# Gate and linear matrices of an expert as one transfer each, with a renumbered contraction index

**Profile.** The page is one execution under the profiler, slowest core; times in us unless marked ns, Lnnn a source line. Parts: engine busy times, 40 slices in busy tenths (PEclk is TensorE's granted clock), DMA queues, the critical chain, the costliest instruction groups (busy, mean ns, idle before and its releaser), DMA issues. The chain is left out here.

```text
span 2272.3 us, 31838 instructions
## 1 busy us (share of the span) xinstructions
PE 2144.7 (94%) x13702; PEld 1527.3 (67%) x13702; DVE 945.1 (42%) x1389; ACT 723.9 (32%) x973; POOL 17.5 (1%) x34
## 2 busy tenths in 40 slices
PE   8999999999898879988989899999999999999998
PEld 5787884333333333333333499999999999999998
DVE  5755664111111111111111286457645564575452
ACT  4234543111111101101111254544533545445342
POOL 0100000000000000000000000000000000000000
PEclk9999999999999999999999999999999999999999
DMA  9752264999999999999999834444345444443442
GB/s 390 285 185 93 89 249 202 427 428 428 427 427 428 428 426 428 427 428 424 429 428 427 377 122 182 153 149 186 149 149 204 155 180 157 174 152 149 186 186 75
DMA packets 50504, 624.07 MB, mean 275 GB/s; under 512 B 7488, under 2 KB 8576, under 8 KB 9536
## 3 DMA queue, kind: packets, MB, share of 16 engines
q1 hardware_dynamic: 45856, 603.79, 65.3%
q0 software_dynamic: 4224, 18.09, 2.4%
q10 hardware_dynamic: 288, 0.12, 0.0%
HBM read 620.92 MB, written 1.05 MB: 274 GB/s over the span
## 5 line engine op out<-in xcount | busy, mean ns | idle before, releaser
L1714 PE MATMUL bank<-ring,arenaA 128*64 128x512 f32 x3072 | 692.9, 600 | 39.8 <-DMA ring<-in_w_lin 27.0
L1714 PEld LDWEIGHTS bank<-ring,arenaA 128*64 128x64 f32 x3072 | 210.7, 138 | 462.8 <-issue 389.4
L2635 DVE TENSOR_TENSOR ring_rounded<-ring,ring_rounded 128x2048 fp32r<-128x2048 f32 (+1 forms) x156 | 337.1, 2204 | 112.4 <-ACT ring_rounded L1011 112.3
L1011 ACT ACTIVATE ring_rounded<-ring 128x2048 fp32r<-128x2048 f32 (+1 forms) x156 | 279.6, 1841 | 156.5 <-DMA ring<-in_w_ffn_down 51.2
L1807 PE MATMUL bank<-arena_rounded,ring_rounded 128*128 128x256 f32 x2496 | 305.8, 283 | 0.0
L1807 PEld LDWEIGHTS bank<-arena_rounded,ring_rounded 128*128 128x128 f32 x2496 | 299.4, 190 | 3.8 <-issue 3.3
L2597 DVE TENSOR_SCALAR arenaA<-bank 128x512 f32<-128x512 f32 x32 | 22.1, 692 | 500.1 <-PE bank L1714 499.9
L2065 PE MATMUL bank<-arena_rounded,ring_rounded 128*128 128x256 f32 x1920 | 229.0, 281 | 0.0
L2065 PEld LDWEIGHTS bank<-arena_rounded,ring_rounded 128*128 128x128 f32 x1920 | 228.6, 190 | 0.0
L1049 ACT ACTIVATE arenaA<-bank 128x512 f32<-128x512 f32 (+1 forms) x84 | 49.4, 590 | 231.4 <-PE bank L1807 142.2
L997 ACT ACTIVATE arenaA<-bank 128x512 f32<-128x512 f32 x32 | 19.1, 597 | 324.7 <-PE bank L1759 324.7
(11 more groups left out here) (376 smaller groups left out, 2109.4 us busy)
## 6 DMA issues: line engine op xcount, KB each, us to landing
ring<-in_w_lin SPq DMA_DIRECT2D x64, 2048.0 KB, 25.6
ring<-in_w_down SPq DMA_DIRECT2D x64, 2048.0 KB, 21.5
ring<-in_w_gate SPq DMA_DIRECT2D x64, 2048.0 KB, 23.2
ring<-in_w_in SPq DMA_DIRECT2D x34, 2048.0 KB, 7.5
ring<-in_w_ffn_gate SPq DMA_DIRECT2D x10, 2048.0 KB, 7.4
ring<-in_w_ffn_up SPq DMA_DIRECT2D x10, 2048.0 KB, 7.4
ring<-in_w_ffn_down SPq DMA_DIRECT2D x10, 2048.0 KB, 7.3
ring<-in_w_in SPq DMA_DIRECT2D x16, 1024.0 KB, 5.6
```

Source lines behind the costliest of these rows:

```text
L1011: act.activation(place2(name + "_hi", ringR)[:, a:b, :], place2(name)[:, a:b, :], ACT.Copy).then_inc(w_hi, 1)
L1714: last = pe.matmul(bank[b][k * SLOTS:(k + 1) * SLOTS, :], lhsT(c), slot(j)[:, c % 4, k * 512:(k + 1) * 512], start=False, stop=(c == DC - ...
L2635: dve.tensor_tensor(place2(name, ringR)[:, a:b, :], w[:, a:b, :], hi[:, a:b, :], ALU.subtract).then_inc(w_lo, 1)
```

**Starting point.**

| | us |
|---|---|
| median of three runs | 2272.26 |
| the profiled execution | 2274.08, its span 2272.3 |
| PE busy over the span | 2144.7 (94%) |
| PE busy from 900 to 1000 us | 90.22 |
| PE busy from 1200 to 1260 us | 53.62 |
| first matmul of the experts (L1714) | at 365.48 |
| last group of them | from 1287.40, for 7.09 |

**Reference program.**

```python
gate = minimum(x @ w_gate[e] + b_gate[e], LIMIT)
lin  = clip(x @ w_lin[e] + b_lin[e], -LIMIT, LIMIT)
a    = gate * sigmoid(ALPHA * gate) * (lin + 1)
y    = a @ w_down[e] + b_down[e]          # times the token's weight, added to its row
```

**Modification.** The gate and the linear matrix of an expert are each loaded by one transfer of 4 MB into two neighbouring slots, eight successive rows on a partition instead of four in each half, from the third expert on. The first two experts keep loads by halves, each of them four of the eight rows of every partition. The down matrix keeps its two loads. A whole transfer waits until both of its slots are free, and TensorE waits for it once, ahead of its first chunk. The contraction index is renumbered to match, where the tokens are split into high and low parts (`h2hi`, `h2lo`).

```diff
--- before.py
+++ after.py
@@ -470,7 +470,8 @@
         bias_hi = sem("bias_hi")
         bias_lo = sem("bias_lo")
         npass_set = sem("npass_set")
-        moe_in = [sem(f"moe_in{i}") for i in range(RING)]
+        moe_in = {j: sem(f"moe_in{j}") for j in (0, 2, 4, 5)}
+        moe_half = [sem(f"moe_half{w}") for w in range(2)]
         moe_used = sem("moe_used")
         moe_sel = sem("moe_sel")
         moe_x = sem("moe_x")
@@ -669,27 +670,49 @@
                     sp.dma_start(bias[:, :, :].rearrange("p a b -> p (a b)"), A["window_bias"]).then_inc(wbias_in, 16)
                     sp.dma_start(v2T[:, :], A["vectors_2"]).then_inc(vec2_in, 16)
 
-            def expert_slab(e, j):
-                w = A[("w_gate", "w_lin", "w_down")[j // 2]][0]
-                src = w[e, 512 * (j % 2):512 * (j % 2) + 512, :] if isinstance(e, int) else \
-                    w[bass.DynSlice(e, 1), 512 * (j % 2):512 * (j % 2) + 512, :].rearrange("a k n -> (a k) n")
-                sp.dma_start(slot(j), src.rearrange("(p r) n -> p r n", r=4)).then_inc(moe_in[j], 16)
+            def matrix(e, w):
+
+                m = A[("w_gate", "w_lin", "w_down")[w]][0]
+                return m[e, :, :] if isinstance(e, int) else m[bass.DynSlice(e, 1), :, :].rearrange("a k n -> (a k) n")
+
+            def eighths(e, w, j, rows):
+
+                src = matrix(e, w).rearrange("(p r) n -> p r n", r=8)[:, rows, :]
+                dst = ring[:, 2 * w * SLAB:(2 * w + 2) * SLAB].rearrange("p (r n) -> p r n", r=8)[:, rows, :]
+                return sp.dma_start(dst, src)
+
+            def half_slab(e, j):
+
+                w, h = j // 2, j % 2
+                if w == 2:
+                    src = matrix(e, w)[512 * h:512 * h + 512, :].rearrange("(p r) n -> p r n", r=4)
+                    sp.dma_start(slot(j), src).then_inc(moe_in[j], 16)
+                else:
+                    eighths(e, w, j, slice(4 * h, 4 * h + 4)).then_inc(moe_in[j - 1] if h else moe_half[w], 16)
+
+            def whole_slabs(e, used):
+
+                for w in range(2):
+                    sp.wait_ge(moe_used, used + (2 * w + 2 - RING))
+                    eighths(e, w, 2 * w, slice(0, 8)).then_inc(moe_in[2 * w], 16)
+                for j in (4, 5):
+                    sp.wait_ge(moe_used, used + (j + 1 - RING))
+                    half_slab(e, j)
 
             for j in (2, 3, 4, 5, 0, 1):
                 sp.wait_ge(*freed(N1 - RING + j))
-                expert_slab(0, j)
-            with sp.Fori(1, E) as e:
-                for j in range(RING):
-                    sp.wait_ge(moe_used, e * RING + (j - RING + 1))
-                    expert_slab(e, j)
+                half_slab(0, j)
+            for j in range(RING):
+                sp.wait_ge(moe_used, j + 1)
+                half_slab(1, j)
+            with sp.Fori(2, E) as e:
+                whole_slabs(e, e * RING)
             sp.wait_ge(npass_set, 1)
             npass = sp.value_load(npass_sb[0:1, 0:1], min_val=1, max_val=MAXPASS)
             with sp.If(npass > 1):
                 with sp.Fori(1, npass) as p:
                     with sp.Fori(0, E) as e:
-                        for j in range(RING):
-                            sp.wait_ge(moe_used, p * (E * RING) + e * RING + (j - RING + 1))
-                            expert_slab(e, j)
+                        whole_slabs(e, p * (E * RING) + e * RING)
 
             for L in range(2):
                 for n, name in enumerate(slots2):
@@ -961,7 +984,7 @@
             act.activation(nrow, bank[6][:, 0:T], ACT.Copy).then_inc(rt_bandc, 1)
             for g in range(4):
                 act.wait_ge(h2_turned, g + 1)
-                act.activation(h2hi[:, g // 2, 4 * (g % 2):4 * (g % 2) + 4, :], bank[g][:, :].rearrange("p (i r) -> p r i", r=4),
+                act.activation(h2hi[:, g // 2, :, 64 * (g % 2):64 * (g % 2) + 64], bank[g][:, :].rearrange("p (i r) -> p r i", r=8),
                                ACT.Copy).then_inc(h2_copied, 1)
 
             act.wait_ge(rt_top, 1)
@@ -1703,13 +1726,15 @@
                                          start=(k == 0), stop=(k == 3))
                 last.then_inc(moe_x, 1)
 
-            def products(n, w, b, lhsT, bias):
+            def products(n, n_in_group, w, b, lhsT, bias):
 
                 pe.matmul(bank[b][:, :], bias, bparts[:, w, :], start=True, stop=False, skip_group_check=True)
                 for c in range(DC):
                     j = 2 * w + c // 4
-                    if c % 4 == 0:
+                    if j in moe_in and c % 4 == 0:
                         pe.wait_ge(moe_in[j], n * 16 + 16)
+                    if n_in_group < 2 and c == 0 and w < 2:
+                        pe.wait_ge(moe_half[w], 16 * n_in_group + 16)
                     for k in range(2):
                         last = pe.matmul(bank[b][k * SLOTS:(k + 1) * SLOTS, :], lhsT(c), slot(j)[:, c % 4, k * 512:(k + 1) * 512],
                                          start=False, stop=(c == DC - 1), skip_group_check=True)
@@ -1750,8 +1775,8 @@
                             pe.wait_ge(moe_xts, n + 4)
                         pe.wait_ge(moe_bsel, n + 1)
                         x = lambda c: xeT[i // 4][:, c, (i % 4) * SLOTS:(i % 4 + 1) * SLOTS]
-                        products(n, 0, 3, x, biasSel[:, i % 2, :])
-                        products(n, 1, 4, x, biasSel[:, i % 2, :])
+                        products(n, i, 0, 3, x, biasSel[:, i % 2, :])
+                        products(n, i, 1, 4, x, biasSel[:, i % 2, :])
                         if i in (2, 4, 6):
                             scatter(it * 4 + (i // 2 - 1))
                         pe.wait_ge(moe_a, n + 1)
@@ -1765,7 +1790,7 @@
                         pe.wait_ge(moe_ats, n + 1)
                         if i:
                             pe.wait_ge(moe_ys, n)
-                        products(n, 2, 5, lambda c: aT[:, (c % 4) * P + (c // 4) * SLOTS:][:, 0:SLOTS], biasSel[:, i % 2, :])
+                        products(n, i, 2, 5, lambda c: aT[:, (c % 4) * P + (c // 4) * SLOTS:][:, 0:SLOTS], biasSel[:, i % 2, :])
                     scatter(it * 4 + 3)
 
             pe.matmul(bank[5][:, 0:1], K["ident"][:, :], ones[:, 0:1], start=True, stop=True).then_inc(c_lin, NG2)
@@ -2533,8 +2558,8 @@
             dve.memset(stage[:, 61:62], 0.0).then_inc(rt_sel, 1)
             for g in range(4):
                 dve.wait_ge(h2_copied, g + 1)
-                c = slice(4 * (g % 2), 4 * (g % 2) + 4)
-                dve.tensor_tensor(h2lo[:, g // 2, c, :], bank[g][:, :].rearrange("p (i r) -> p r i", r=4), h2hi[:, g // 2, c, :].bitcast(F32),
+                c = slice(64 * (g % 2), 64 * (g % 2) + 64)
+                dve.tensor_tensor(h2lo[:, g // 2, :, c], bank[g][:, :].rearrange("p (i r) -> p r i", r=8), h2hi[:, g // 2, :, c].bitcast(F32),
                                   ALU.subtract).then_inc(h2_split, 1)
 
             dve.wait_ge(rt_pe, 3)
```

**Predicted.** The prediction took the expert stage to be bound by its weight loads, not TensorE. From 2272.3 us it took 5.1 us for packets and added 3.4 us for the late start at the end: about 2271 us, range 2265 to 2277.

**Effect.** New time over old: 1.0019, so close to no change.

The kernel after takes 2276.15 us (median of 21 runs, 2271.9 to 2281.8), the kernel before 2271.83 us in the same 21 rounds (2268.75 to 2275.95). The ratio is 1.0019, its 95% interval 1.0012 to 1.0026: 2.7 to 5.9 us slower. The forecast was 2271 us, 1.3 us faster, with 2277 us as the edge of its range. The profiled execution of the kernel after took 2273.44 us, span 2271.6: 2.7 us under its median, and that of the kernel before, with 2274.08 us, is 2.2 us over its own, so the traces may show less of the loss than most runs had.

A forecast was written before the change was run, and what follows sets the result against it.

The forecast's parts named there:

- coarser releases don't starve the queue: Expert-stage load queue: releases come some 3.7 us later for the first half, out of 25.6 us; no cost counted.
- The packets: Expert weight loads: 32 KB data packets save 288 packets at 9.5 ns for 30 experts, about 5.1 us gained in all.
- The late start at the end: Last linear matrix: all 32 matmuls start at the late landing, 3.4 us more on the path to everything behind.
- the same delay hides in the middle of the stage: Mid-stage linear products: the late start costs nothing, since one expert still fits into the arrival of the next.
- large packets that bring nothing: Expert loads: 32 KB packets move like two of 16 KB, late start remains, TensorE lags: 2277 us; chance of slower 0.20.

**Why the prediction was wrong.**

The prediction said 2271 us, 1.3 us faster; the kernel became 4.3 us slower (2.7 to 5.9), still within the stated range.

**The main cause.** Both slots of a matrix now come free together and TensorE starts on a matrix only when all of it is there, so the load queue is refilled later and runs dry where TensorE stops 5 to 6 us at the turn of its loop over eight experts (at the second turn the DMA share is down to 0.04 from 841 to 842 us, where it is 1.03 in the kernel before). In the trace the DMA share falls behind the three turns to 0.86, 0.81 and 0.92, where it stayed at 0.99 to 1.01 before, and the turns cost 9.1 us of landings and no longer 4.7. With gate and linear matrix of the first two experts of each group loaded and awaited by halves again, the kernel took 2272.55 us, 1.0002 of before (0.9992 to 1.0012). With TensorE's loop turning every 16 experts and nothing else changed it took 2272.63 us, 0.9998 of before (0.9988 to 1.0009), and two of the three stops and dips were gone, while the turn that stayed kept both. Part of that second gain is the stops' own: the kernel before, given the same loop, gained 2.0 us.

**The step that failed** is that coarser releases don't starve the queue, as they come some 3.7 us later out of 25.6 us from issue to landing. The 25.6 us was the median of an undisturbed stretch, 900 to 960 us, which holds no turn. At a turn the figure is what the stop leaves of it: the shortest time from issue to landing of a linear load was 15.3 us before and 14.5 us after, of a gate load 12.8 and 12.1. These times hold the load's own transfer, an estimated 4.9 us for 2 MB at 428 GB/s and 9.7 us for 4 MB at 432: ahead of the gate load there were still 7.9 us of work before, and 2.4 us after. At the second turn the DMA engines are busy for only 0.50, 0.19 and 0.04 of each us from 839 to 842 us: the queue is empty. Two delays add up there: the median from issue to landing is 3.6 us shorter, since TensorE starts a linear product at the whole landing (7.09 us of matmuls behind it instead of 3.65), and the first release after the stop comes 2.8 us later (841.44 instead of 838.67 us). The prediction took a stage at 428 GB/s throughout as one with room to spare in its queue, and did not look at TensorE's three stops, which stand in the trace of before as 5.70, 5.37 and 5.34 us, with a granted clock of 0.66 in the ten us from 590 and from 830 us. It put the whole term at nothing; it measured 4.4 us.

**The packets: right, though the gain was 0.6 us smaller.** 5.1 us of gain was predicted from 9.5 ns of one DMA engine's time a packet. Between turns an expert's loads take 29.21 us and no longer 29.36, 0.15 us x 30 = 4.5 us; and the kernel with the waits of after but 16 KB packets took 2281.17 us, 5 us more than the kernel after.

**The late start at the end: right in its size, incomplete in its cause.** 3.4 us more was predicted, because a whole linear matrix is multiplied only behind its last landing. From that landing to the down product it is 10.48 us and no longer 7.04. But with the last expert alone by halves the kernel took 2276.42 us, no less than the kernel after: its trace shows that only the 1.30 us wait went, as TensorE then was the bound, late from the expert ahead. The claim that the same delay hides in the middle of the stage held for an ordinary expert, not at the end of the stage nor at a turn.

**The sum.** In the traces: -4.5 us packets, +4.4 us turns, +3.4 us matmuls behind the last landing, together +3.3 us. The stage in these two traces is 2.5 us longer and the medians say +4.3, so 1 us either way stays open. Without the turns it would have been -1.1 us, close to the prediction's -1.3: but for the one term put at nothing, its sum holds. With experts 0, 1 and 7 of each group by halves neither turns nor end should cost, and 20 experts keep a gain of 0.15 us each, 3 us in all; measured were 2271.75 us, 0.9997 of before (0.9988 to 1.0007), so a gain over the kernel before is not shown. That the measured time lies inside the stated range, near its slower edge of 2277 us, is luck: that edge stood for large packets that bring nothing, and the packets paid; the time went elsewhere.

**The stop itself** has no releaser in the profile. That it belongs to the jump back is shown by the loop of 16, which loses exactly two of three. The DMA queue that carries instructions goes with it. In the kernel before it moves four packets in the 100 us from 900, but three from 588 to 606 us, around the first stop (DMA view of that window):

```profile
q8 instruction: 3, 0.05, 1.1%
```

It does so at the other two turns too (825 to 843, 1062 to 1080 us). With 16 experts a turn, in the kernel before as in the kernel after, it moves none in the first and third of these windows. The Trainium skill, Runtime: NRT & Kernel Launch, section Instruction fetch mechanics, says that a taken branch whose target isn't at hand forces a fetch by DMA before execution goes on; the place of the stop, its missing releaser and these packets agree, but no run here separates the fetch from other costs of the jump.

**What to carry to other kernels.**

A stage that its loads bound has a margin, and the margin that counts is the smallest one, at the worst stop of the consumer, not the median from issue to landing. Before making transfers or releases coarser, look for the consumer's longest stops (turns of a loop above all), take the time from issue to landing there less the load's own transfer, and subtract both the later landing and the later release. Here, halves for the few loads around a stop brought back the time of before; that large packets elsewhere then leave a gain was not shown.

**What the runs showed of the hardware that was not expected.**

- A turn of TensorE's loop stopped it for 5.2 to 6.1 us in every run read, and the granted clock of the window of ten us that held its sequel was 0.66 to 0.70 in most cases: the 32 matmuls behind it took 8.4 to 9.8 us and not 7.09.
- In the kernel before each stretch with a turn took 1.5 to 1.6 us longer than its experts' 29.36 us each, with the DMA share at 0.99 to 1.02; with 16 experts a turn, 570.74 to 629.49 us shows two experts in 58.75 us, no excess. But an expert without a turn (983.66 to 1014.58 us) lost 1.6 us too. How time is lost with busy DMA engines is open.
- Waits of 2.2 us, which whole landings brought in place of 1.24 us, came before a lower granted clock in half of the cases: in the kernel after four linear products behind such waits took 8.66 to 8.78 us, with a granted clock of 0.83 around the first of them (476 to 486 us), while four others behind an equal wait took 7.09 us. What decides between them is open. The kernel before has no such wait. As the kernel with the first two experts of each group by halves has slowed products too (8.79 us) and is as fast as before, they are not the main cause.
